# Branch projections started beside the last branch's norm, their inputs split earlier, and weight-modulation groups cut in halves, in a two-layer hybrid diffusion trunk on one core

## The edit

- **Halves.** In "ml", "state" and "pairs" a mod group becomes two items of two units, `moda` and `modb`, with a bg unit between where there is one; only `modb` is evacuated. A turn comes after the next bg unit. Where a stage has such halves, bg items all take the first bank of its pair and mods and turns the second. The groups of "hg" stay whole.
- **Early splits.** In rounds 3 to 10 of "pairs" ACT rounds one 384-column chunk of y_hg or y_ml (`y_hi`) and DVE subtracts it (`low_y`): eight chunks of each kind. The tiles lie in other places of SBUF, so that this can be done while the scan's tiles live.
- **Branch by branch.** Both meetings are gone. The 12 branch units run all blocks of y_hg, then of y_ml, then of y_mb; PE waits for four chunks of y_lo at each branch's start. The norm of y_mb runs beside units 0 to 3: after units 1, 2 and 3 PE transposes one tile of it, all into bank 2. The banks of the units are (0, 1) and (3, 7). ACT loads its table for the root at the end of `ssd`.
- **Merging.** The sums go into the first branch's gate tiles; ACT instead of DVE rounds them into `h_hi`; the factor 0.5 is put into the modulation's gate (j = 5) instead of a pass over the sums. `out_proj` waits for `br_z` and then, in its first unit, chunk by chunk for `br_hi`. `modulations` comes after unit 7.

The diff, cut to its core:

```diff
 def gated(*bg, mod=()):
-        out = []
+        out, turns = [], []
         for n in range(max(len(bg), 2 * len(mod))):
             out += one("bg", bg[n]) if n < len(bg) else []
+            out += one("turn", *turns)
+            turns = []
             if n < 2 * len(mod):
                 g = mod[n // 2]
-                if n % 2 == 0:
-                    out += one("mod", g)
-                elif g % BATCH == BATCH - 1 or g == groups - 1:
-                    out += one("turn", g // BATCH)
+                out += one("modb" if n % 2 else "moda", g)
+                if n % 2 and (g % BATCH == BATCH - 1 or g == groups - 1):
+                    turns.append(g // BATCH)
+        out += one("turn", *turns)
...
+                    if stage in ("ml", "state", "pairs") and stage in gathered:
+                        banks = (pool[kind != "fm"],)
+                    else:
+                        banks = (pool[k % len(pool)],)
+                        k += 1
...
 # tensor engine
             def branches(l):
-                pe.wait_ge(br_y, 3)
-                for mblk in range(4):
-                    for c in range(3):
...
+                pe.wait_ge(pr_e, 24)
+                pe.wait_ge(evac, N_EVAC[l])
+                for n in range(U_BR):
+                    c, mblk = divmod(n, 4)
+                    u = UM[l] + U_IN[l] + n
+                    if mblk == 0:
+                        pe.wait_ge(br_y, NH * (c + 1))
+                    unit_split(pe, l, u)
+                    if n >= 2:
+                        pe.wait_ge(br_z, n - 1)
...
+                    last.then_inc(w_used, 1)
+                    if 1 <= n <= NT:
+                        t = n - 1
+                        pe.wait_ge(nm_y, 2 * NT + t + 1)
+                        if t:
+                            pe.wait_ge(nm_out, 2 * NT + t)
+                        for g in range(NH):
+                            last = nc.tensor.transpose(ps[2][:, g * P:(g + 1) * P], nyn[:, g, :], ident)
+                        last.then_inc(nm_tr, 1)
 
             def out_proj(l):
-                pe.wait_ge(br_hi, KC)
+                pe.wait_ge(br_z, U_BR)
...
+                    for c in range(KC):
+                        if b == 0:
+                            pe.wait_ge(br_hi, c + 1)
+                        last = block_product(ps[b % 2][:, 0:T], u, h_hi, h_lo, [(c, c)], c == 0, c == KC - 1)
...
                 ssd(l)
-                meet(pe, MEET["ssd", 0])
-                normed(2)
-                meet(pe, MEET["br_in", 0])
                 branches(l)
...
 # scalar engine
                 for r in range(16):
                     if r < 15:
                         pair(9 + r, 64 + 32 * ((r + 1) % 2) + (r + 1) // 2)
+                    if 0 <= r - FIRST_Y < EARLY_Y:
+                        b, k = divmod(r - FIRST_Y, NH)
+                        if b and k == 2:
+                            act.wait_ge(stored, l * (16 * STORES) + 16 * STORES)
+                        act.copy(y_hi[b][k][:, :], (y_hg, y_ml)[b][:, k, :]).then_inc(br_a, 1)
                     for it in items(l, "pairs", r):
                         gate_out(l, it)
+                af(eps[:, 2:3], eps[:, 0:1], ACT.Sqrt)
 
             def branches(l):
...
+                for t in range(NT):
+                    act.wait_ge(sd_y, t + 1)
+                    if t:
+                        act.wait_ge(nm_ms, 2 * NT + t)
+                    af(nsq[...], mz[:, t, :], ACT.Square).then_inc(nm_sq, 1)
+                    act.wait_ge(nm_ms, 2 * NT + t + 1)
+                    af(nsm[:, 1, 0:1], nsm[:, 0, 0:1], ACT.Sqrt, scale=1.0 / MIX, bias=eps[:, 1:2]).then_inc(nm_sd, 1)
+                    unit_ahead(t)
+                    if t:
+                        turned_out(2, t - 1, ps[2])
+                unit_ahead(3)
+                turned_out(2, NT - 1, ps[2])
+                act.wait_ge(nm_out, 3 * NT)
+                for k in range(NH):
+                    act.copy(y_hi[2][k][:, :], y_mb[:, k, :]).then_inc(br_a, 1)
+                for n in range(4, 9):
+                    unit_ahead(n)
                 for mblk in range(4):
-                    for c in range(3):
-                        ahead(l, UM[l] + U_IN[l] + 3 * mblk + c)
+                    act.wait_ge(br_z2, mblk + 1)
+                    for k in range(2 * mblk, 2 * mblk + 2):
+                        act.copy(h_hi[:, k, :], gate(k)[:, 0, :]).then_inc(br_h, 1)
+                    if mblk < 3:
+                        unit_ahead(9 + mblk)
...
 # vector engine, branches
+                def gated_unit(n):
+                    c, mblk = divmod(n, 4)
+                    unit_done(dve, l, UM[l] + U_IN[l] + n)
+                    for j in range(2):
+                        gt = gate(8 * c + 2 * mblk + j)[:, 0, :]
+                        last = stt(gt, gt, 1.0, ps[BR_BANKS[n % 2][j]][:, 0:T], ALU.add, ALU.mult)
+                    last.then_inc(br_z, 1)
+                    if c == 0:
+                        return
...
+                    z = gate(2 * mblk, 2)
+                    sum_ = tt(z, z, gate(8 * c + 2 * mblk, 2), ALU.add)
...
+                sums(0)
+                scaled(0)
+                gated_unit(0)
+                sums(1)
+                scaled(1)
+                gated_unit(1)
+                sums(2)
+                scaled(2)
+                gated_unit(2)
+                gated_unit(3)
+                for n in (4, 5):
+                    gated_unit(n)
+                    low_mb(2 * n - 8)
+                    low_mb(2 * n - 7)
+                gated_unit(6)
+                gated_unit(7)
+                modulations(l)
+                for n in range(8, 12):
+                    gated_unit(n)
+                    if n > 8:
+                        low_z(n - 9)
+                low_z(3)
```

More of the change, by code:

```diff
@@ L711, in project @@
                 for bank in banks:
-                    if bank_before[l][what, bank] and not (kind == "tm" and what[1]):
+                    if bank_before[l][what, bank] and kind != "modb" and not (kind == "tm" and what[1]):
                         pe.wait_ge(evac, bank_before[l][what, bank])
-                if kind == "mod":
-                    for m in range(4):
+                if kind in UNITS and kind != "turn":
+                    first = 2 if kind == "modb" else 0
+                    for m in range(UNITS[kind]):
                         unit_split(pe, l, UM[l] + u + m)
-                        mod_product(ps[banks[0]], u + m, m).then_inc(w_used, 1)
+                        mod_product(ps[banks[0]], u + m, first + m).then_inc(w_used, 1)
                     return
@@ L1198, in tmp_free, with turned_out, normed @@
                     act.wait_ge(post, buf_user)
-            def normed(b, src, groups, width, then=None):
+            def turned_out(b, t, bank):
                 lnp = PAR["normg"] + 4 * b
-                def turned_out(t):
-                    act.wait_ge(nm_tr, b * NT + t + 1)
-                    dst = (y_hg, y_ml, y_mb)[b]
-                    for g in range(NH):
-                        last = af(dst[:, g, t * P:(t + 1) * P], ps[2 + t % 2][:, g * P:(g + 1) * P], ACT.Copy,
-                                  scale=par[:, lnp + g:lnp + g + 1])
-                    last.then_inc(nm_out, 1)
+                act.wait_ge(nm_tr, b * NT + t + 1)
+                for g in range(NH):
+                    last = af((y_hg, y_ml, y_mb)[b][:, g, t * P:(t + 1) * P], bank[:, g * P:(g + 1) * P], ACT.Copy,
+                              scale=par[:, lnp + g:lnp + g + 1])
+                last.then_inc(nm_out, 1)
+            def normed(b, src, then=None):
                 for t in range(NT):
@@ L2059, in ssd, with low_y @@
                                 weigh(1 + d)
+                def low_y(i):
+                    b, k = divmod(i, NH)
+                    dve.wait_ge(br_a, i + 1)
+                    if b and k == 2:
+                        dve.wait_ge(stored, l * (16 * STORES) + 16 * STORES)
+                    tt(y_lo[b][k][:, :], (y_hg, y_ml)[b][:, k, :], y_hi[b][k][:, :].bitcast(F32),
+                       ALU.subtract).then_inc(br_y, 1)
                 def skipped(r):
```

184 lines of the change are left out of this document (79 added, 105 removed).

## What the kernel has to compute

```python
y_hg = _head_rms(o_hg, p['hg_norm_g']) * jax.nn.silu(hg)
y_ml = _head_rms(h_ml, p['ml_norm_g']) * jax.nn.sigmoid(mo)
...
y_mb = y_mb + p['mb_d'][:, None] * mx
y_mb = _head_rms((y_mb.reshape(bsz, seq, MB_DINNER) * jax.nn.silu(mz))[:, :, None], p['mb_norm_g'])
br = jnp.stack([y_hg, y_ml, y_mb], axis=2)
proj = jnp.einsum('blcr,crd->blcd', br, p['w_branch'])          # 3 branches, 512 -> 1024
gates = jax.nn.sigmoid(bg.reshape(bsz, seq, N_BRANCH, D_MODEL))
y = jnp.einsum('blcd,de->ble', gates * proj, p['w_out'])
...
mod = jnp.einsum('bd,lde->lbe', jax.nn.silu(c), w_mod) + b_mod   # shift, scale, gate of every sub-layer
x = _layernorm(ALPHA * x + g2 * y, p['ln_g'][1], p['ln_b'][1])
```

## Baseline

| | |
|---|---|
| median of 3 runs | 2714.01 us (2713.17 to 2715.07) |
| the profiled execution | 2712.65 us, of which the span of the profile is 2710.8 us |
| PE busy | 2385.8 us, 88% |
| POOL busy | 1560.9 us, 58% |
| DVE busy | 1152.6 us, 43% |
| ACT busy | 1057.0 us, 39% |
| mean granted clock of PE | 0.94 |
| DMA | 323.30 MB, mean 119 GB/s |

### Profiler output for the unedited kernel

The page is one execution under the profiler, slowest core; times in us unless marked ns, Lnnn a source line. Parts: engine busy times, 40 slices in busy tenths (PEclk is TensorE's granted clock), DMA queues, the critical chain, the costliest instruction groups (busy, mean ns, idle before and its releaser), DMA issues.

```text
span 2710.8 us, 37419 instructions
## 1 busy us (share of the span) xinstructions
PE 2385.8 (88%) x13110; PEld 2201.3 (81%) x13110; DVE 1152.6 (43%) x1848; ACT 1057.0 (39%) x1614; POOL 1560.9 (58%) x1188
## 2 busy tenths in 40 slices
PE   5999988998777878899989999889987786889997
PEld 2999988777465768899989999877775686889997
DVE  5322162645654236633243321537355532673313
ACT  4443255244533552433243322553344324243322
POOL 4898555675536855566546656556744332656653
PEclk8999999999888989999999999999988898999998
DMA  7565333343434533344434433333523222334431
GB/s 241 171 187 168 122 102 114 118 147 111 125 89 128 177 109 95 99 125 129 117 95 125 124 110 123 101 101 126 164 84 98 79 72 63 94 101 125 128 117 65
DMA packets 93468, 323.30 MB, mean 119 GB/s; under 512 B 11040, under 2 KB 14368, under 8 KB 92960
## 3 DMA queue, kind: packets, MB, share of 16 engines
q1 hardware_dynamic: 87552, 312.03, 37.8%
q10 hardware_dynamic: 5792, 9.56, 1.1%
HBM read 317.35 MB, written 4.20 MB: 119 GB/s over the span
## 4 chain that ended last, share of the span: by engine, by line
issue 45%; POOL 44%; PE 10%; POOLq 1%; DVE 1%; ACT 0%; DVEq 0%
POOL wlo L561 44%; PE ps L593 3%; PE ps L595 3%; PE ps L594 3%; POOLq L573 0%; POOLq L575 0%; DVE x L1637 0%; DVE x L1622 0%; DVE x L1649 0%; DVE rstd L1631 0%; PE ps L643 0%; PE ps L651 0%; PE ps L634 0%; ACT std L1125 0%; DVE vb L1662 0%
## 5 line engine op out<-in xcount | busy, mean ns | idle before, releaser
L561 POOL TENSOR_TENSOR wlo<-raw,whi 128x512 fp32r<-128x512 f32 (+2 forms) x1184 | 1560.7, 1345 | 1115.7 <-ACT whi L1052 1085.7
L1052 ACT CAST whi<-raw 128x1024 fp32r<-128x1024 f32 (+1 forms) x600 | 615.3, 1038 | 982.9 <-PE ps L595 670.1
L593 PE MATMUL ps<-h_hi,whi 128*128 128x384 f32 x2224 | 761.0, 342 | 32.5 <-DVE h_lo L2132 13.0
L594 PE MATMUL ps<-h_lo,whi 128*128 128x384 f32 x2224 | 750.3, 337 | 0.0
L595 PE MATMUL ps<-h_hi,wlo 128*128 128x384 f32 x2224 | 750.1, 337 | 0.0
L593 PEld LDWEIGHTS ps<-h_hi,whi 128*128 128x128 f32 x2224 | 424.0, 191 | 45.5 <-DVE h_lo L2132 13.6
L594 PEld LDWEIGHTS ps<-h_lo,whi 128*128 128x128 f32 x2224 | 423.8, 191 | 3.3 <-issue 2.0
L595 PEld LDWEIGHTS ps<-h_hi,wlo 128*128 128x128 f32 x2224 | 422.8, 190 | 0.0
L593 PE MATMUL ps<-act_hi,whi 128*128 128x384 f32 x704 | 240.7, 342 | 8.1 <-DVEq L515 5.8
L594 PE MATMUL ps<-act_lo,whi 128*128 128x384 f32 x704 | 239.1, 340 | 0.0
L595 PE MATMUL ps<-act_hi,wlo 128*128 128x384 f32 x704 | 239.0, 339 | 0.0
(11 more groups left out here) (318 smaller groups left out, 2950.6 us busy)
## 6 DMA issues: line engine op xcount, KB each, us to landing
raw<-in_w_in SPq DMA_DIRECT2D x248, 512.0 KB, 3.6
raw<-in_w_gu SPq DMA_DIRECT2D x132, 512.0 KB, 3.6
raw<-in_w_first SPq DMA_DIRECT2D x68, 512.0 KB, 3.6
raw<-in_w_down SPq DMA_DIRECT2D x64, 512.0 KB, 3.6
raw<-in_w_down SPq DMA_DIRECT2D x32, 384.0 KB, 3.1
raw<-in_w_branch SPq DMA_DIRECT2D x24, 512.0 KB, 3.5
raw<-in_w_mod SPq DMA_DIRECT2D x16, 512.0 KB, 4.6
raw<-in_w_out SPq DMA_DIRECT2D x16, 512.0 KB, 3.6
```

What stands on the lines that cost most here:

```text
L561: last = nc.gpsimd.tensor_tensor(wlo[s][:, a:b], raw[s][:, a:b], whi[s][:, a:b].bitcast(F32), ALU.subtract)
L593: mm(out, hi_, xh[:, xc, :], start=start and n == 0, stop=False)
L594: mm(out, hi_, xl[:, xc, :], start=False, stop=False)
L1052: act.copy(whi[m][:, 0:w], raw[m][:, 0:w]).then_inc(w_hi, 1)
```

## Timing with the edit

Faster: a run takes 3.1% less time than it did.

The changed kernel takes 2629.99 us (median of 4 runs, 2628.77 to 2633.62) against 2713.99 before, a ratio of 0.9692 (0.9676 to 0.9709). The forecast was 2638, in a range from 2620 to 2660: the gain is 84.0 us where 75.5 were worked out. The profiled execution takes 2633.62, its span 2631.8.

The account below looks back on a forecast made before the run. PE, busy 88% of the span, was taken as the bound, with holes and low clock behind them. Layer 0's end 31.7 + layer 1's 34.3 + halves 10 - splits 0.5 = 75.5 us saved, giving 2638 us, range 2620 to 2660.

Parts of the forecast that it names:

- The length of the mixer's end: From pairs' last matmul to out_proj's first: 28.8 us less in layer 0; layer 1's stretch 32.8 us less.
- hand-over: PE's short waits around the branch units: 1.0 us (layer 0) and 0.3 (layer 1) at the start, 1.4 at the end.
- The norm fits: Beside the branch units, each norm tile is ready before PE wants it; smallest slack 1.5 us in layer 1, 3 in layer 0.
- The clock after the last hole: At out_proj's start the clock no longer falls, saving 2.9 us in layer 0 and 1.5 in layer 1.
- Nothing added: At out_proj's last chunks, chunk 7 arrives about 4.4 us after PE's end, wanted at 5.0, so no wait is charged.
- The early splits: In "pairs", early rounding and subtraction cost 0.5 us (0 to 1), only from layer 1's two rounds without a unit.
- The halves: In layer 0's "ml", "state" and "pairs", halved modulation groups save 10 of 16.4 us of POOL waits, range 0 to 20.
- It can't all vanish: Some of the 16.4 us of POOL waits must stay, since in "pairs" PE's work is 95 us and POOL's 88 to 93.
- B: Rival: halves in layer 0 give nothing, as POOL loses evenly what it lost in bursts; 2648 us, chance 0.15.
- C: Rival: the norm doesn't fit beside the branch units, PE waits 20.0 us plus about 3 a layer of clock; 2664, chance 0.12.
- D: Rival: all 16.4 us of POOL waits go, 4 of the scan's chain in "ml", transposes at lower price; 2626, chance 0.08.
- E: Rival, slower: layer 0's sixteen bg units share one bank per stage, PE waits 4.5 us each, 72 us; chance 0.03.

Follow-up runs that it names:

- again: The changed kernel once more, unaltered, on the same chip as its parts: 2632.42 us, ratio 0.9701 to the kernel before.
- control: The changed kernel unaltered again, run beside later edits on the same chip: 2633.84 us, ratio 0.9705 to the kernel before.
- halves_only: The kernel before with only the modulation groups of "ml", "state" and "pairs" cut in halves: 2692.42 us, ratio 0.9916.
- norm_first: The changed kernel with the last norm's three tiles transposed before the first branch unit, not between units: 2656.70 us, ratio 0.9791 to the kernel before.

## Afterwards

### Why the prediction was right and where it was off

**The length of the mixer's end: right.** Layer 0's 28.8 us of length measured 28.7 (83.7 before, 55.0 after). In layer 1, from the last matmul of pairs, 87.4 us became 54.0: the 53.66 of the window and 0.3 ahead of it (last matmul of pairs at 2228.34, first branch matmul at 2228.63); 33.4, where 32.8 was forecast. Each hand-over came out near its estimate: 1.0 and 0.3 at the start, 1.7 and 1.5 us at the end for 1.4. In between two misses cancel, which is luck: in layer 0 the unit with a set of transposes behind it took 4.59 to 4.67 us against 4.23, so some 0.4 for each set and not 0.85, and the units took 4.23 us and not 4.16.

**The norm fits: right, step by step.** By the queues the tiles were to be ready 4.8, 10.7 and 15.4 us in; DVE's scalings of the three tiles end at 975.37, 981.88 and 986.31, that is 4.7, 11.2 and 15.7 us after 970.63, and PE, which comes to them at 9.5, 14.2 and 18.8, never waits for one.

**The clock after the last hole: mostly given back.** 2.9 and 1.5 us were counted. The clock is indeed 1.00 in the first 4 us of out_proj in both layers of the profile after. But the step "Nothing added" for out_proj's last chunks failed. It took each chunk at 0.6 us of DVE, and the subtraction takes 1.6. At 1028.30 and 1030.79 PE waits for h_lo. From the first to the 23rd matmul of out_proj it is 5.45 us (1031.07 - 1025.62), 1.6 over the 3.81 of an undisturbed run of them. That eats 1.6 us in each layer, all of layer 1's gain and half of layer 0's. It was worked out by a row of a lone subtraction, though the earlier trace rows had shown that the two engines slow each other. The premise that the clock stays up behind so short a hole is not safe either: in layer 0 the same program had 0.62 in again and 0.57 in control over these 4 us. The 23rd matmul started 5.50 and 5.52 us after the first even so, as the low clock there cost what the waits cost in the profile after.

The Trainium skill says that a VectorE instruction with two SBUF inputs and a GpSimd one that reads SBUF exclude each other by the ports that they share (SBUF — State Buffer, "Who interferes with whom"). The 1632 ns of h_lo and the 1646 of yml against 558 agree, and so does the fall to 556 when the order is turned round. The prediction used this rule for POOL's loss, and the loss that cost time was DVE's. POOL was to lose up to 5 us in "pairs" of layer 0 to the early splits, and was busy 88.03 us there, against 87.83 in halves_only.

**The early splits: the mechanism right, the size off.** The two rounds without a unit were named, at 0.5 us with a bound of 1. Measured: 2.4, because the wait brings the clock down behind it. The bound was taken from the work alone.

**The halves: the mis-sized term.** 10 us of a range from 0 to 20 was taken, and 23 measured, beyond the range. Two sentences failed: "It can't all vanish" and, behind it, PE's 95 us as fixed work. By the earlier trace rows the same PE row had a clock of 0.98 in "pairs" and 0.87 in "state", which tells that a part of the busy time is itself a result of the holes.

**The sum again.** The end of the mixer, forecast at 66.0 less 0.5, is what lies between halves_only and the changed kernel: 2692.42 less 2632.42 of the same comparison, 60.0. 65.5 less 3.2 for h_lo and 1.9 for the splits gives 60.4. With 22.8 for the halves the gain is 83, against 84.0 measured. So the forecast of 75.5 was 5 us too high on one part and 13 too low on the other, and is as near as it is because the two offset each other in part.

**The rivals.** B (halves give nothing) and C (the norm does not fit) are refuted by halves_only and norm_first. D came nearest on the halves and on the chain in "ml" (20.4 us for the 22.8 measured), and was wrong in that it let the mixer's end give all. E, the one on the other side, shows nowhere: no wait of PE on ACT's evacuation of a bg unit stands among the waits of "pairs". Its own price, 72 us, was also below the 75.5 that it had to exceed to make the kernel slower.

**What stays open.** "Ml" of layer 1 takes from 49.9 to 52.5 us in kernels with the same halves there. Why a branch unit takes 4.23 us in the profile after, and 4.16 before, was not tried. That PE's busy time moves with the order of its work is shown; which hole brings the clock down is not.

### What to carry to other kernels

When PE waits in bursts for a helper engine, spread the work of that helper evenly over PE's queue, and price it with the clock: read the granted clock of the stage and count the busy time over what it would be at 1.00 as part of the wait. Measure it stage by stage: over "ml", "state" and "pairs" it gained 23 us, and a like edit in "hg" lost 12. Move a norm beside matmuls that don't need it, if each tile's ready time, followed through three queues, comes before PE wants it. Put DVE's two-input work where POOL is idle, best directly behind the ACT cast that it waits for anyway: the same instruction took 556 or 1632 ns (medians) by its place in the queue.

### What the runs showed of the hardware that was not expected

- **A hole's price in clock is not fixed.** After the same hole before out_proj in layer 0, 1.70 and 1.76 us long, the first 4 us ran at 1.00 in the profile after and at 0.57 in control, which is the same program:

```profile
1025.62:1029.62 4.00, 3.69 (x19) 3.37 (x20) 4.00 (x5) 1.87 (x3) 3.17 (x3) 1.00 0.45 132
```

```profile
1022.60:1026.60 4.00, 4.00 (x14) 4.00 (x15) 4.00 (x5) 1.88 (x3) 3.16 (x3) 0.57 0.42 123
```

- At 0.57 PE does 14 matmuls where it does 19 at 1.00, and yet control's 23rd matmul starts 5.52 us after the first against 5.45: PE had then no wait for h_lo to make.
- **DVE's subtraction beside POOL takes three times as long**, 1632 to 1646 ns against 558, which is longer than the 1.3 us that one of POOL's subtractions takes on average (1342 ns).
